# Final norm of a one-core mixture-of-experts trunk: tiles centred one by one, third tile's bias by an adding transfer

**Profile.** How to read it: one execution, slowest core, us unless ns; L and a number is a source line. 1 busy time by engine, 2 the same in 40 slices (tenths; PEclk the granted TensorE clock), 3 DMA queues, 4 the chain that set the end, 5 groups by cost and what they waited for, 6 DMA issues and landing times.

```text
span 1223.8 us, 18279 instructions
## 1 busy us (share of the span) xinstructions
PE 1195.7 (98%) x5764; PEld 973.0 (80%) x5766; DVE 1083.2 (89%) x824; ACT 866.6 (71%) x550; POOL 206.6 (17%) x106
## 2 busy tenths in 40 slices
PE   7899999999999999999999999999999999999995
PEld 6877888888888888888888888888888888888883
DVE  3878999999999999999999999999999999999996
ACT  2347777777777777777777777777777777777773
POOL 0100111222221112222211122222111222221200
PEclk7789999999999999999999999999999999999998
DMA  9959999999999999999999999999999999999962
GB/s 336 419 217 315 369 378 355 372 393 382 349 340 407 400 356 395 386 381 364 375 379 373 348 396 355 388 343 373 364 394 357 390 398 368 378 395 386 324 224 70
DMA packets 88467, 437.32 MB, mean 357 GB/s; under 512 B 12842, under 2 KB 14762, under 8 KB 55680
## 3 DMA queue, kind: packets, MB, share of 16 engines
q1 hardware_dynamic: 77024, 416.38, 88.5%
q0 software_dynamic: 8704, 17.28, 6.3%
q10 hardware_dynamic: 2720, 3.43, 0.9%
HBM read 421.97 MB, written 16.32 MB: 358 GB/s over the span
## 4 chain that ended last, share of the span: by engine, by line
PE 93%; DVE 3%; DMA 1%; ACT 1%; issue 0%; SPq 0%; DVEq 0%; ACTq 0%
PE ps_gu L416 20%; PE ps_gu L417 19%; PE ps_gu L419 19%; PE ps_y L434 9%; PE ps_y L440 9%; PE ps_y L436 9%; PE ps_t L393 3%; DMA xin<-in_x 1%; DVE low L1018 1%; PE ps_gu L401 1%; PE ps_t L1395 1%; PE ps_gu L1349 0%; PE ps_t L468 0%; PE ps_y L1362 0%; DVE stats L958 0%; DVE xin L996 0%
## 5 line engine op out<-in xcount | busy, mean ns | idle before, releaser
L1018 DVE TENSOR_TENSOR low<-gu_ring,high 128x2048 fp32r<-128x2048 f32 x260 | 592.1, 2288 | 60.8 <-ACT high L635 60.8
L635 ACT ACTIVATE high<-gu_ring 128x2048 fp32r<-128x2048 f32 x260 | 498.5, 1918 | 163.7 <-PE ps_gu L419 133.8
L416 PE MATMUL ps_gu<-high,xt_high 128*128 128x512 f32 x1024 | 409.5, 400 | 3.3 <-DVE xt_low L1136 3.1
L417 PE MATMUL ps_gu<-low,xt_high 128*128 128x512 f32 x1024 | 400.8, 391 | 0.0
L1018 DVE TENSOR_TENSOR low<-wd_ring,high 128x2048 fp32r<-128x2048 f32 x124 | 283.9, 2289 | 34.9 <-ACT high L635 34.9
L635 ACT ACTIVATE high<-wd_ring 128x2048 fp32r<-128x2048 f32 x124 | 237.7, 1918 | 74.3 <-PE ps_gu L419 74.3
L419 PE MATMUL ps_gu<-high,xt_low 128*128 128x512 f32 x1024 | 274.7, 390 | 0.0
L416 PEld LDWEIGHTS ps_gu<-high,xt_high 128*128 128x128 f32 x1024 | 192.7, 188 | 48.2 <-issue 6.8
L419 PEld LDWEIGHTS ps_gu<-high,xt_low 128*128 128x128 f32 x1024 | 192.6, 188 | 41.5
L417 PEld LDWEIGHTS ps_gu<-low,xt_high 128*128 128x128 f32 x1024 | 192.9, 188 | 38.0
L806 POOL DMA_INDIRECT xg<-h_rows,gidx x31 | 56.6, 1827 | 827.9 <-issue 827.9
(11 more groups left out here) (189 smaller groups left out, 601.1 us busy)
## 6 DMA issues: line engine op xcount, KB each, us to landing
gu_ring<-in_moe_wgu SPq DMA_DIRECT2D x256, 1024.0 KB, 7.4
wd_ring<-in_moe_wd SPq DMA_DIRECT2D x124, 1024.0 KB, 7.4
gu_ring<-in_moe_wd SPq DMA_DIRECT2D x4, 1024.0 KB, 9.7
acc_rows<-h SPq DMA_DIRECT2D x5, 512.0 KB, 10.0
xin<-in_x SPq DMA_DIRECT2D x4, 512.0 KB, 12.1
h_rows<-h SPq DMA_DIRECT2D x4, 512.0 KB, 9.5
gu_bias<-gu_bias_parts SPq DMA_DIRECT2D x128, 3.0 KB
gu_ring<-acc_rows SPq DMA_DIRECT2D x4, 512.0 KB, 8.3
```

What stands on the lines that cost most here:

```text
L416: nc.tensor.matmul(ps_gu[0:MC, n, :], xt_high[:, k, :], high[:, s, cols], start=False, stop=False)
L417: nc.tensor.matmul(ps_gu[0:MC, n, :], xt_high[:, k, :], low[:, s, cols], start=False, stop=False)
L635: nc.scalar.activation(high[:, ring_slot(e, unit), :], raw(e, unit), ACT.Copy).then_inc(high_ready, 1)
L1018: nc.vector.tensor_tensor(low[:, s, :], raw(e, unit), high[:, s, :].bitcast(F32), ALU.subtract)\
```

**Old kernel.**

- median of 3 runs: 1225.16 us (1224.25 to 1225.8)
- profiled execution: time, span: 1225.61 us, 1223.8 us
- PE (TensorE) busy: 1195.7 us, 98% of the span
- DVE (VectorE) busy: 1083.2 us, 89%
- ACT (ScalarE) busy: 866.6 us, 71%
- POOL (GpSimd) busy: 206.6 us, 17%
- chain that ended last: PE 93%, DVE 3%, DMA 1%, ACT 1%

**Task.**

```python
def _layer_norm(x, g, b):
    xf = x.astype(F32)
    mu = xf.mean(-1, keepdims=True)
    var = jnp.mean(jnp.square(xf - mu), -1, keepdims=True)
    return ((xf - mu) * lax.rsqrt(var + LN_EPS) * g.astype(F32) + b.astype(F32)).astype(x.dtype)
...
        h = _layer_norm(DEEPNORM_ALPHA * h + y, ln_g[i, 0], ln_b[i, 0])
        y = _moe(h, router_w[i], router_b[i], moe_wgu[i], moe_bgu[i], moe_wd[i], moe_bd[i])
        h = _layer_norm(DEEPNORM_ALPHA * h + y, ln_g[i, 1], ln_b[i, 1])
    return h[:, N_META:]
```

**Change tried.**

`FILLED` becomes 3: three tiles of the output are filled with the bias ahead, ScalarE scales the third too, and GpSimd adds it; VectorE's bias pass and the plain store of that tile are gone. VectorE's order is written out: each tile is centred right after its sum, the first inverse roots come behind the third tile's sum, and both last tiles are centred before their variances. ScalarE squares the third tile before it scales the first two.

```diff
--- before.py
+++ after.py
@@ -58,7 +58,7 @@
 WARM_CHOSEN = 6
 WARM_PLACE = 3
 WARM_SECOND = 6
-FILLED = 2
+FILLED = 3
 PARTS = 3
 
 UW = 2 * F
@@ -597,13 +597,10 @@
                     sp.wait_ge(low_ready, nth(E - 1, (DN, 0)) + 1)
                     sp.dma_start(gain2, ln_g[0, 1].partition_broadcast(P)).then_inc(wide2_landed, 16)
                     sp.dma_start(bias2, ln_b[0, 1].partition_broadcast(P)).then_inc(wide2_landed, 16)
-            for t in range(FILLED, NT - 1):
-                sp.wait_ge(last_ready, t - FILLED + 1)
-                sp.dma_start(out[0, t * P:(t + 1) * P, :], final_rows[:, t, :]).then_inc(out_stored, 16)
-            sp.wait_ge(last_ready, NT - FILLED + 1)
+            sp.wait_ge(last_ready, 2)
             sp.dma_start(out[0, (NT - 1) * P:, BANK:], final_rows[:, NT - 1, BANK:]).then_inc(out_stored, 16)
             sp.wait_ge(out_added, 16 * FILLED)
-            sp.wait_ge(out_stored, 16 * (NT - FILLED + 1))
+            sp.wait_ge(out_stored, 16 * 2)
 
         @block.scalar
         def _(act):
@@ -778,20 +775,34 @@
 
             nc.scalar.activation(std[:, 0:1], cst[:, C_ID:C_ID + 1], ACT.Sqrt).then_inc(table_loaded, 1)
             act.wait_ge(table_loaded, 1)
-            for t in range(NT):
+            def square_last(t):
+
                 act.wait_ge(last_mean, t + 1)
                 nc.scalar.activation(last_sums[t], sum_rows[:, t, :].rearrange("p (b n) -> p b n", b=2), ACT.Square,
                                      bias=neg_mean[:, t:t + 1], accum_out=squares[:, t:t + 1]).then_inc(last_squared, 1)
-                if t % 2 == 1:
-                    act.wait_ge(last_var, t // 2 + 1)
-                    nc.scalar.activation(std[:, t - 1:t + 1], var[:, t - 1:t + 1], ACT.Sqrt).then_inc(last_std, 1)
-                    act.wait_ge(last_rstd, t // 2 + 1)
-                    act.wait_ge(last_centred, t + 1)
-                    for u in (t - 1, t):
-                        if u < FILLED:
-                            nc.scalar.activation(final_rows[:, u, :], final_rows[:, u, :], ACT.Copy,
-                                                 scale=rstd[:, u:u + 1]).then_inc(last_scaled, 1)
-            act.wait_ge(last_ready, NT - FILLED)
+
+            def roots(t):
+
+                act.wait_ge(last_var, t // 2 + 1)
+                nc.scalar.activation(std[:, t:t + 2], var[:, t:t + 2], ACT.Sqrt).then_inc(last_std, 1)
+
+            def scale_last(t):
+
+                act.wait_ge(last_rstd, t // 2 + 1)
+                act.wait_ge(last_centred, t + 1)
+                nc.scalar.activation(final_rows[:, t, :], final_rows[:, t, :], ACT.Copy, scale=rstd[:, t:t + 1])\
+                    .then_inc(last_scaled, 1)
+
+            square_last(0)
+            square_last(1)
+            roots(0)
+            square_last(2)
+            scale_last(0)
+            scale_last(1)
+            square_last(3)
+            roots(2)
+            scale_last(2)
+            act.wait_ge(last_ready, 1)
             act.dma_start(out[0, (NT - 1) * P:, 0:BANK], final_rows[:, NT - 1, 0:BANK]).then_inc(out_stored, 16)
 
         @block.gpsimd
@@ -1292,15 +1303,19 @@
                 dve.wait_ge(last_step, done + 4)
                 nc.vector.tensor_tensor(r, r, f, ALU.mult).then_inc(last_rstd, 1)
 
-            for t in range(0, NT, 2):
-                add_last(t)
-                add_last(t + 1)
-                if t == 0:
-                    dve.wait_ge(wide2_landed, 32)
-                centre_last(t)
-                variances(t)
-                centre_last(t + 1)
-                inverse_roots(t)
+            add_last(0)
+            dve.wait_ge(wide2_landed, 32)
+            centre_last(0)
+            add_last(1)
+            centre_last(1)
+            variances(0)
+            add_last(2)
+            inverse_roots(0)
+            centre_last(2)
+            add_last(3)
+            centre_last(3)
+            variances(2)
+            inverse_roots(2)
             dve.wait_ge(last_centred, NT)
             dve.wait_ge(last_rstd, NT // 2)
 
@@ -1310,8 +1325,6 @@
                                                scalar=rstd[:, t:t + 1], in1=bias2[:, cols], op0=ALU.mult, op1=ALU.add)\
                     .then_inc(last_ready, 1)
 
-            for t in range(FILLED, NT - 1):
-                spread_last(t, slice(0, D))
             spread_last(NT - 1, slice(0, BANK))
             spread_last(NT - 1, slice(BANK, D))
```

**Predicted.** The last 20 us, VectorE's final groups and the stores, set the end: despite 2.1 us off VectorE, the third adding transfer lands at 1224.3 against 1223.3, +1.0 us, filling free. Forecast 1226.2 us, range 1224.0 to 1228.2.

**After the run.** About level: a run takes 0.38% more time than it did.

The changed kernel took 1229.15 us (median of 7 runs, 1227.89 to 1230.37) against 1224.79 us (1223.72 to 1226.53) for the kernel before: ratio 1.0038, 95% interval 1.0028 to 1.0048. That is 4.4 us slower. The prediction, 1226.2 us, was a time 1 us later than before, with a chance of 0.80 for a change within 0.2% and 0.13 for a slowdown of more; the measured time is 0.38% longer and lies above its range.

A forecast was written before the change was run, and what follows sets the result against it.

The forecast's parts named there:

- VectorE's work: Final norm's tail: dropping the third tile's bias pass (1.3 us) and centring the fourth earlier bring the last store 2.1 us earlier.
- Start of the third adding transfer: In the tail: ScalarE scales the third tile from 1215.5 to 1216.6, and GpSimd starts its adding transfer near 1217.1.
- The first two: First two adding transfers of the tail: go out near 1212 instead of 1211.25, because ScalarE squares the third tile first.
- Cost of adding: Output stores at the end: an adding tile takes 3.1 us of all sixteen transfer engines, a plain one about 1.3 us.
- Landing of the third adding transfer: At the end: lands between 1222.2 and 1226.0, taken as 1224.3 with crowding, against 1223.3 for today's last store: +1.0 us.
- From the last landing to the end: Kernel's close: end taken 0.5 us after the last landing, with no term for GpSimd's own end.
- The longer filling: Filling of the output with the bias, 40 us before the end: should cost nothing.
- The strongest way to the other side: Adding transfer finds engines nearly free, lands in about 5 us: 0.8 us gained, 1224.4 us or 1223; faster by over 0.2%: 0.07.

**Why the kernel became slower, and why the prediction missed its size.**

The kernel went from 1224.79 to 1229.15 us (ratio 1.0038, 1.0028 to 1.0048). The main cause is the third tile's adding transfer, the last work of GpSimd: it lands last of all, 1.9 us later than the last store did before, and GpSimd's closing DRAIN, the instruction that ends its part of the program, ends only 2.7 us after it has landed. Before, the same DRAIN ended together with the last store and cost nothing; now it adds 2.4 us. With the third tile stored plainly by SyncE instead, and everything else of the change kept (its bias left out), the kernel took the time of before, ratio 0.9998 (0.9989 to 1.0008). With nothing but the third adding transfer put into the old order, it took 1.0031 times that (1.0021 to 1.0041).

Point by point, with times counted from VectorE's first sum of the final norm:

- **VectorE's work, forecast 2.1 us shorter to the last store: right.** Without the third tile's bias pass and with the fourth tile centred while ScalarE squares it, the last store was issued 15.2 us after the first final sum instead of 17.5, 2.3 us earlier. It bought nothing, as this store was no longer what the end waited for; it landed 2.5 us before the third adding transfer.
- **Start of the third adding transfer, forecast about 15.7 us after the first final sum: right within 0.6 us.** It was 15.2. Before, the last of GpSimd's transfers started at 10.6. The first two, forecast to start later by 0.75 us because ScalarE squares the third tile first, started 0.7 us later.
- **Cost of adding, forecast 3.1 us of all transfer engines for each tile against 1.3 plainly: right.** The same three transfers took 48.8% of a stretch of 19 us with adding, so 3.1 us for each, and 20.8% when they only stored, so 1.3.
- **Landing of the third adding transfer: mis-sized by 0.9 us.** The forecast took the middle of 5.1 and 8.9 us and a little for crowding, so that the last landing would move 1.0 us. It took 8.7 us, and the last landing moved by 1.9 us. The second adding transfer, still moving, needed 9.3 us itself. In the old order, where the third started 1.1 us later, it landed in 6.4 us, at 22.7 instead of 23.9: in these two executions the earlier start brought no earlier landing. How much each of the competing transfers contributed was not separated.
- **From the last landing to the end: the step that failed.** The forecast let the kernel end 0.5 us after the last landing, as the trace of before seemed to show. That was true of a plain store by SyncE, but the forecast had no term for GpSimd's own end. GpSimd has a closing DRAIN of its own, which ended 2.6 us after its second adding transfer had landed; this transfer had landed 2.5 us ahead of the last store, so that the DRAIN ended at 22.1, together with SyncE's wait for that store, and its cost did not show. When the adding transfer became the last to land, the full 2.7 us stood behind it: 2.9 us from landing to end, 2.4 more than forecast. This term alone is over half of the 4.4 us; the landing's 0.9 us beyond the forecast is the rest of the miss.
- **The longer filling, forecast free: right.** The kernel with that filling and only two adding transfers took the time of before. The forecast put it 40 us before the end; it had landed 52 us before the end, which only helps.
- **The strongest way to the other side, a quick landing in 5 us: did not happen,** and with the DRAIN behind it it would have gained nothing: landing at 20.3 us, it would have ended near 23.2, against 22.4 before (an estimate: the measured start at 15.2, 5.1 us, and the 2.9 us from landing to end). Its sum was also off by 0.3 us: by the forecast's own times such a landing, at 1222.2, is 1.1 us ahead of the old last one at 1223.3, not 0.8.

The Trainium skill, in "Perfetto Trace Analysis", section "DMA Instruction — SWDGE (GPSIMD)", says that a GpSimd transfer's reported end is the end of writing its descriptors, not of the movement of data. The trace agrees: the third adding transfer is shown with 0.86 us and landed 8.7 us after its start. The closing DRAIN, started beside that transfer, is the row that covers the rest.

That the DRAIN follows the landing and not the start was shown by two runs: with the old order it lasted 9.1 us behind a transfer that landed in 6.4, and with only 32 of 1,024 columns added it lasted 6.2 us. That it belongs to GpSimd's queue and not to adding was shown by letting the same three transfers store plainly: all rows had landed at 18.7 us and the span ended at 21.6; with three such stores from SyncE instead, they had landed at 18.6 and the span ended at 19.1. These two kernels measured 1.0000 (0.9990 to 1.0009) and 0.9969 (0.9956 to 0.9981) of the time before.

What stays open: with the small transfers the DRAIN ended 3.5 us after the landing, not 2.7. The DRAIN also takes time of its own: in the kernel in which GpSimd stored no tile it lasted 5.05 us although GpSimd's last transfer had landed 0.9 us before it began. With the small transfers it ended 5.3 us after GpSimd had finished issuing the last one, so its own time may have set its end there and not the landing; no run separates the two. Nor is it shown why the new order alone gains nothing (ratio 0.9998): its last store was issued 1.1 us earlier but took 5.4 us to land in place of 4.4, so that it landed as late as before, and what slowed it was not separated. The DRAIN, behind a second adding transfer that starts 0.7 us later, ended 0.1 us before SyncE's closing instructions, so a quicker store would have gained next to nothing.

**What to carry to other kernels.**

Look at the closing instructions of every engine, not only at the last landing: a full-tile transfer from GpSimd cost this kernel its landing and then 2.6 to 2.7 us of DRAIN. Here the last rows to be ready did better through SyncE, and GpSimd would have had to be done that much earlier. An engine whose closing instruction ties with the end has no slack at all: list such ties before moving work to it. An adding store saves a pass of VectorE (1.3 us here) and pays with 1.8 us more of all transfer engines, and at the end of this kernel, where the stores already overlap, that did not pay.

**What the runs showed of the hardware.**

- GpSimd's closing DRAIN started with its last transfer and ended 2.63, 2.67, 2.63, 2.67, 2.63 and 2.67 us after the landing of that transfer, in six kernels, whatever the landing took (3.5 to 10.0 us), and 3.5 us after it where each transfer moved only 16 KB. It lasted 6.2 to 12.6 us in these seven kernels, while SyncE's closing DRAIN took 13 ns and ScalarE's 148 ns.
- Where the last GpSimd transfer lay far ahead of the end, its DRAIN (5.05 us, from 1166.3) was hidden and cost nothing. It lasted that long although that transfer had already landed.
- An adding transfer of 512 KB landed in 5.1 to 10.0 us, a plain one from the same queue in 3.5 (median of three); the adding ones took 2.3 times the share of the transfer engines.
